# A stick-breaking attention layer on eight cores: value products two heads behind, splits behind the work they held up, and a new order of the first loads

## The chip, the cores and the metric

The kernel runs on the 8 cores of one Trainium2 chip, in one launch. The metric is the device time in microseconds (us) of the slowest core. Each core computes 128 of the 1024 rows of the output and reads all weights itself; the cores exchange nothing.

## What is computed

One layer: stick-breaking attention, then a SwiGLU feed-forward part, each between two RMS norms and added to its input. Everything is float32. Cut to what matters:

```python
# x: (1, 1024, 1024); 16 heads of 64; D_FF = 2816
hn = rmsnorm(x, ln_mix_pre)
q, k, v = split(hn @ w_qkv, 3)                     # w_qkv: (1024, 3072)
z = q @ k.T * 64 ** -0.5                           # per head
log_stay = where(before, log_sigmoid(-z), 0)       # before: key strictly ahead of query
log_pass = cumsum(log_stay, reverse=True) - log_stay
a = where(before, exp(log_sigmoid(z) + log_pass), 0)
x = x + rmsnorm((a @ v) @ w_o, ln_mix_post)
hn = rmsnorm(x, ln_ffn_pre)
g, u = split(hn @ w_gu, 2)
x = x + rmsnorm((silu(g) * u) @ w_down, ln_ffn_post)
```

## The kernel before

Each core holds its rows of tokens reversed, so that the reversed sum over keys becomes a running product along the free axis. A float32 product is made of three products in TensorE's faster 32-bit format: an operand is **split** into a high half (a rounding copy on ScalarE, `split_hi`, line 416, and for tokens `tokens_high`, line 428) and a low half (what is left, on VectorE, `split_lo`, line 637, and `tokens_low`, line 657), and `three` (lines 881 to 883) adds high x high, high x low and low x high in PSUM. Weights come in **units** of 128 x 1024 (512 KB) in the fixed order of `UNITS` (line 54): two units of the first quarter of values, eight of queries, key units of two heads each, the further quarters of values, the output matrix, then gate/up units `g` and down units `d` of eleven feed-forward chunks. All are loaded by SP's queue, in that order, each into one of few raw slots as soon as its last user is through (`load_unit`). A split needs its slot of high halves free (`used`).

Five engines each run a list written out by hand; semaphores join them. A wait holds up all that stands behind it on its engine.

*Start (lines 379 to 395, 446 to 495, 684 to 727, 959 to 987).* The tokens come in four pairs of 128-feature tiles; the first pair comes in two halves, the first 512 tokens through ScalarE's queue, the others through SP's. ScalarE's queue also carries the gains `gain`, which every token split needs. TensorE runs `WARM` products on constants, then `first_values(kt)` for eight feature tiles (24 products of 256 columns each), with the query units 0 to 3 between them from the fourth tile on (`q_unit`, 6 products of 512 columns), the mean squares (line 967), query units 4 to 7, and the first keys (`k_tiles(0, 0, ...)`). VectorE makes, behind the low half of the last query unit, eight operations that spread the inverse norms (line 717), two value tiles, and then the low half of the first key unit.

*Attention (TensorE lines 1042 to 1063, ScalarE 525 to 539, VectorE 779 to 802).* Sixteen heads in four blocks of four (`QUARTER`). In its turn for head e TensorE makes the key tiles of head e + 2 (`k_tiles(p + 1, h, ...)`, three products of 512 columns for each of eight feature tiles), the scores of head e (`scores`, two halves of the keys, each waiting for `k_lo`), the transposes of the weights of head e - 1 (`weights_transpose`), and the products of weights and values of an earlier head (`weigh_values`, line 1024, eight products). In every fourth turn the value tiles of the next quarter follow (`v_tile`). For a head ScalarE makes two sigmoids of each half of the scores, the high half of the transposed weights (`weights_high`, which waits until the products of the head before are through) and the high half of the keys (`k_high`, line 506). VectorE makes the running product (`scan`, line 753), scales the keys (line 682), multiplies the weights (line 758), makes the low half of a weight unit in the heads of `SPLITS` (0, 1, 2, 4, 5, 8, 9), the low half of the keys (`k_low`, line 739), the low half of the transposed weights (line 746), and sums the products of an earlier head (`head_sum`, which waits for them). In these heads `split_lo` stands ahead of `k_low`, for both heads of a pair:

```python
weigh(e)
if e in SPLITS:
    split_lo(INDEX[SPLITS[e]])
k_low(p + 1, h)
```

*Feed-forward entry (TensorE lines 1082 to 1144, VectorE 815 to 862).* After the last output product TensorE runs `WARM_FFN` transposes of a constant, transposes the gated tokens in two chunks of 512 features (line 1089), and makes gate and up products of the first chunk (`gate_up(0, ...)`, line 1107). For each of the four units it makes the products with the tokens' high halves and then with their low halves, waiting for the latter in the first and third unit. `hidden_transpose` and `down` of a chunk follow one chunk behind. VectorE makes the low halves of units `FFN0 + 2` and `+ 3`, of the tokens (line 836), of `FFN0 + 4` to `+ 7` (line 841), then for each chunk the gating (lines 848 and 853), three splits, the low half of the hidden values (line 858) and three splits.

## Time and profile before

| | |
|---|---|
| median of 3 runs | 399.89 us (389.56 to 400.33) |
| the profiled execution's time | 388.62 us |
| its span, slowest core (core 1) | 386.8 us (383.8 to 386.8 over the cores) |
| TensorE busy on core 1 | 358.4 us (93%) |
| VectorE busy | 289.2 us (75%) |
| ScalarE busy | 207.3 us (54%) |
| loads | 57.68 MB read, 150 GB/s over the span |
| mean granted TensorE clock | core 1: 0.996, core 5: 0.986, core 7: 0.985 |

The span reaches from the first to the last instruction of one core in one execution; the time of that execution holds also what lies around it. In the rows further down PE is TensorE, DVE VectorE, ACT ScalarE, POOL GpSimd, SP the engine that issues most loads. A row of a timeline gives the start, the duration, engine, line, operation, and in brackets how long the engine stood idle before it and what released it. Products are pipelined: rows of neighbours overlap, and the step from start to start is what one costs.

### The profile page before, as it was taken

The page shows a single profiled execution, that of the slowest core. Times are in us where ns is not written, and L with a number is a line of the kernel's source. Part 1 is how long each engine was busy: PE and PEld are TensorE (multiplying, and loading weights), DVE is VectorE, ACT ScalarE, POOL GpSimd, SP SyncE. Part 2 cuts the span into 40 slices and gives each one's busy share as a digit, 9 for nine tenths or more (in the row PEclk, how much of TensorE's full clock was granted, in tenths as well). Part 3 has the DMA queues.
Part 4 walks back from the last instruction along what each step waited for, and adds up shares of the span by engine and source line. Part 5 has one row for each costly group of instructions (what it writes and reads, how often), then busy time and mean ns, then how long its engine had stood idle before and what let it go on. Part 6 is the DMA issues. An engine that isn't in the chain of part 4 may idle for free.

```text
span 386.8 us, 5280 instructions; the slowest of 8 cores (383.8 to 386.8 us)
## 1 busy us (share of the span) xinstructions
PE 358.4 (93%) x2035; PEld 305.3 (79%) x2035; DVE 289.2 (75%) x414; ACT 207.3 (54%) x316; POOL 11.7 (3%) x20
## 2 busy tenths in 40 slices
PE   4799989979999989999989999989968999999993
PEld 1799968858999868999868999865656888888872
DVE  0799367698972597962597951589879999999973
ACT  1986366556241555341555331455568776777741
POOL 3000202000000000000000000000010000000000
PEclk9999999999999999999999999999999999999998
DMA  7994341021102020002020000699999999999801
GB/s 193 327 276 182 117 158 56 0 74 38 53 10 100 2 89 22 0 9 102 2 79 30 2 20 36 219 219 318 298 323 345 346 328 304 347 343 348 288 0 55
DMA packets 19609, 58.54 MB, mean 151 GB/s; under 512 B 1920, under 2 KB 6272, under 8 KB 19584
## 3 DMA queue, kind: packets, MB, share of 16 engines
q1 hardware_dynamic: 18768, 57.15, 45.4%
q10 hardware_dynamic: 816, 1.05, 1.2%
q8 instruction: 16, 0.26, 0.3%
q14 instruction: 9, 0.07, 0.1%
HBM read 57.68 MB, written 0.52 MB: 150 GB/s over the span
## 4 chain that ended last, share of the span: by engine, by line
PE 48%; issue 24%; DVE 17%; ACT 6%; DMA 2%; POOL 1%; POOLq 0%; ACTq 0%; DVEq 0%
PE bank L881 11%; PE bank L883 11%; PE bank L882 11%; DVE stay L753 5%; PE bank L1024 3%; PE bank L1012 3%; PE bank L918 2%; DMA gain<-in_mix_pre 2%; PE bank L920 2%; PE bank L919 2%; ACT A L514 2%; ACT stay L512 2%; DVE kk L739 2%; DVE A L758 2%; DVE w_lo L637 2%
## 5 line engine op out<-in xcount | busy, mean ns | idle before, releaser
L881 PE MATMUL bank<-w_hi,hnT_hi 128*128 128x256 f32 (+1 forms) x208 | 61.0, 293 | 0.0
L882 PE MATMUL bank<-w_lo,hnT_hi 128*128 128x256 f32 (+1 forms) x208 | 60.6, 291 | 0.0
L883 PE MATMUL bank<-w_hi,hnT_lo 128*128 128x256 f32 (+1 forms) x208 | 60.6, 291 | 0.0
L881 PE MATMUL bank<-hnT_hi,w_hi 128*128 128x512 f32 x128 | 51.1, 399 | 1.2 <-DVE w_lo L637 1.2
L637 DVE TENSOR_TENSOR w_lo_f<-raw_f,w_hi 128x1024 fp32r<-128x1024 f32 x42 | 49.1, 1219 | 1.7 <-ACT w_hi L416 1.6
L883 PE MATMUL bank<-hnT_hi,w_lo 128*128 128x512 f32 x128 | 50.0, 391 | 0.0
L882 PE MATMUL bank<-hnT_lo,w_hi 128*128 128x512 f32 x128 | 50.0, 390 | 0.0
L753 DVE TENSOR_TENSOR_SCAN stay<-stay,diag_one 128x1024 f32<-128x1024 f32 x16 | 36.6, 2289 | 17.0 <-ACT A L514 16.9
L506 ACT ACTIVATE kk<-k_tmp 64x512 fp32r<-64x512 f32 x32 | 20.2, 632 | 42.6 <-DVE k_tmp L682 42.4
L416 ACT ACTIVATE w_hi<-raw_f 128x1024 fp32r<-128x1024 f32 x42 | 41.7, 1052 | 1.0 <-PE bank L883 0.9
L883 PEld LDWEIGHTS bank<-w_hi,hnT_lo 128*128 128x128 f32 x208 | 39.8, 191 | 0.7
L881 PEld LDWEIGHTS bank<-w_hi,hnT_hi 128*128 128x128 f32 x208 | 39.8, 191 | 0.6
L882 PEld LDWEIGHTS bank<-w_lo,hnT_hi 128*128 128x128 f32 x208 | 39.8, 191 | 0.6
L416 ACT ACTIVATE w_hi<-raw 128x1024 fp32r<-128x1024 f32 x34 | 35.2, 1056 | 8.6 <-PE bank L883 6.0
L674 DVE SCALAR_TENSOR_TENSOR V<-bank,rstd,V 128x128 fp32r<-128x128 f32 x64 | 18.4, 343 | 27.3 <-ACT V L444 27.3
L444 ACT ACTIVATE V<-bank,rstd 128x256 fp32r<-128x256 f32 x32 | 14.3, 476 | 41.9 <-PE bank L883 29.0
L1107 PE MATMUL bank<-w_hi,hT_hi 128*128 128x512 f32 x88 | 35.4, 402 | 0.0
L637 DVE TENSOR_TENSOR w_lo<-raw,w_hi 128x1024 fp32r<-128x1024 f32 x22 | 26.7, 1217 | 4.4 <-ACT w_hi L416 4.4
L512 ACT ACTIVATE stay<-bank 128x512 f32<-128x512 f32 x32 | 19.3, 604 | 18.6 <-PE bank L999 18.4
L881 PEld LDWEIGHTS bank<-hnT_hi,w_hi 128*128 128x128 f32 x128 | 24.1, 188 | 5.9 <-DVE w_lo L637 1.6
L1107 PE MATMUL bank<-w_hi,hT_lo 128*128 128x512 f32 x88 | 27.3, 391 | 1.3 <-DVE hT_lo L836 1.3
L883 PEld LDWEIGHTS bank<-hnT_hi,w_lo 128*128 128x128 f32 x128 | 24.0, 188 | 5.2
(115 smaller groups left out, 707.8 us busy)
## 6 DMA issues: line engine op xcount, KB each, us to landing
raw_f<-in_units SPq DMA_DIRECT2D x42, 512.0 KB, 13.0
raw<-in_units SPq DMA_DIRECT2D x39, 512.0 KB, 4.4
raw_e<-in_units SPq DMA_DIRECT2D x14, 512.0 KB, 14.5
x_in<-in_xT SPq DMA_DIRECT2D x3, 1024.0 KB, 13.2
raw_h<-in_units SPq DMA_DIRECT2D x2, 512.0 KB, 6.5
raw<-in_units SPq DMA_DIRECT2D x2, 256.0 KB, 7.5
x_in<-in_xT ACTq DMA_DIRECT2D x1, 512.0 KB, 8.1
x_in<-in_xT SPq DMA_DIRECT2D x1, 512.0 KB, 9.2
```

The costliest lines, as they stand in the source:

```text
L416: nc.scalar.activation(w_hi(n), raw_at(n), ACT.Copy).then_inc(w_hi_ready, 1)
L444: nc.scalar.activation(v_parts(t)[0], v_bank(q, t), ACT.Copy, scale=rstd[:, t:t + 1]).then_inc(v_hi, 1)
L506: copy = nc.scalar.activation(kk[OWN[h], p % 2, h, cols(c)], k_tmp[OWN[h], c, :], ACT.Copy)
L512: nc.scalar.activation(stay[:, e % 2, 1 + c * HALF:1 + (c + 1) * HALF], ZB[c][:, :], ACT.Sigmoid, scale=-Z_SCALE)
L637: nc.vector.tensor_tensor(w_lo(n), raw_at(n), w_hi(n).bitcast(F32), ALU.subtract).then_inc(w_lo_ready, 1)
L674: low = nc.vector.scalar_tensor_tensor(out=lo[:, r], in0=v_bank(q, t)[:, r], scalar=rstd[:, t:t + 1], in1=hi[:, r].bitcast(F32), op0=ALU.m ...
L753: nc.vector.tensor_tensor_scan(run, run, diag_one[:, :], 0.0, ALU.mult, ALU.add).then_inc(scan_done, 1)
L881: nc.tensor.matmul(dst, a_hi_, b_hi, start=start, stop=False)
L882: nc.tensor.matmul(dst, a_hi_, b_lo, start=False, stop=False)
L883: return nc.tensor.matmul(dst, a_lo_, b_hi, start=False, stop=stop)
L1012: mm = nc.tensor.transpose(TB[b][:, i * P:(i + 1) * P], A[:, e % 2, k * P:(k + 1) * P], ident[:, :])
L1107: mm = nc.tensor.matmul(GUB[f % 2][:, :], tok[:, kt, :], w[:, cols(i)], start=first, stop=last)
```

## The change

1. The first 512 tokens go through SP's queue, as its first load; ScalarE's queue begins with the gains. `WARM` goes from 9 to 13.
2. The split of the first key unit stands ahead of the wait for the inverse norms on ScalarE, and ahead of the eight spreading operations on VectorE.
3. In an attention turn the products of weights and values are those of head e - 2, in the third and fourth turn of a block, behind two key tiles; in the second and third turn they no longer stand at the end with head e - 1. Those of head 12 go behind the first output product.
4. In the second head of a pair `k_low` stands ahead of the split of a weight unit.
5. At the feed-forward entry VectorE splits two units instead of four ahead of the first gating; the two others follow it, and five splits instead of three stand behind the first hidden low half. TensorE makes all first gate products with high halves first, then those with low halves (`first_gate_up`). `WARM_FFN` goes from 16 to 28, and four more transposes of a constant stand behind the first chunk.

```diff
--- before.py
+++ after.py
@@ -23,8 +23,8 @@
 P = 128
 D = 1024
 SEQ = 1024
-WARM = 9
-WARM_FFN = 16
+WARM = 13
+WARM_FFN = 28
 KT = D // P
 NT = SEQ // P
 HALF = 512
@@ -377,6 +377,7 @@
                 sp.dma_start(raw_at(n), units[n]).then_inc(raw_in[raw_of(n)], 16)
 
             every = slice(0, NT)
+            load_x(0, slice(0, NT // 2), x_pair[0])
             sp.dma_start(raw[:, 0, v_cols(0)], units[0, :, v_cols(0)]).then_inc(v_first, 16)
             load_x(0, slice(NT // 2, NT), x_late)
             sp.dma_start(raw[:, 0, v_cols(1)], units[0, :, v_cols(1)]).then_inc(raw_in[0], 16)
@@ -443,8 +444,6 @@
                     act.wait_ge(av_done, QUARTER * q)
                 nc.scalar.activation(v_parts(t)[0], v_bank(q, t), ACT.Copy, scale=rstd[:, t:t + 1]).then_inc(v_hi, 1)
 
-            act.dma_start(x_in[:, 0, 0:NT // 2, :, :].rearrange("p t k c -> p t (k c)"),
-                          xT[0:NT // 2, :, 0:2 * P].rearrange("t p c -> p t c")).then_inc(x_pair[0], 16)
             act.dma_start(gain[:, :], g_mix_pre).then_inc(gain_in, 16)
 
 
@@ -478,11 +477,9 @@
             square(7)
             for kt in range(4, KT):
                 split_hi(INDEX["q", kt])
+            split_hi(INDEX["k", 0])
             act.wait_ge(rstd_done, 1)
-            for t in range(4):
-                v_high(0, t)
-            split_hi(INDEX["k", 0])
-            for t in range(4, 6):
+            for t in range(6):
                 v_high(0, t)
             act.wait_ge(q_part, KT)
             for c in range(2):
@@ -712,14 +709,12 @@
             nc.vector.tensor_scalar_add(ms[:, 0:NT], MSB[:, 0:NT], EPS).then_inc(ms_done, 1)
             split_lo(INDEX["q", 6])
             split_lo(INDEX["q", 7])
+            split_lo(INDEX["k", 0])
             dve.wait_ge(rstd_done, 1)
             for t in range(NT):
                 nc.vector.tensor_scalar(spread[:, t * P:(t + 1) * P], ident[:, :], 0.0, rstd[:, t:t + 1],
                                         ALU.mult, ALU.add).then_inc(spread_done, 1)
-            for t in range(2):
-                v_low(0, t)
-            split_lo(INDEX["k", 0])
-            for t in range(2, NT):
+            for t in range(NT):
                 v_low(0, t)
 
             for b in range(2):
@@ -788,9 +783,12 @@
                     scan(e)
                 k_scale(p + 1, h)
                 weigh(e)
+                if h:
+                    k_low(p + 1, h)
                 if e in SPLITS:
                     split_lo(INDEX[SPLITS[e]])
-                k_low(p + 1, h)
+                if not h:
+                    k_low(p + 1, h)
                 if e % QUARTER == QUARTER - 1:
                     head_sum(e - 1)
                     weights_low(e)
@@ -835,10 +833,10 @@
                 dve.wait_ge(m_hi, c + 1)
                 nc.vector.tensor_tensor(hT2_lo[:, 4 * c:4 * c + 4, :], four(TB[c][:, :]),
                                         hT2_hi[:, 4 * c:4 * c + 4, :].bitcast(F32), ALU.subtract).then_inc(m_lo, 1)
-            n = FFN0 + 8
+            n = FFN0 + 6
             mean_of_halves(NORM_X2, 1)
-            for m in range(FFN0 + 4, FFN0 + 8):
-                split_lo(m)
+            split_lo(FFN0 + 4)
+            split_lo(FFN0 + 5)
             dve.wait_ge(*inverse_ready(NORM_X2))
             inv = rstd[:, NORM_X2:NORM_X2 + 1]
             for f in range(NCH):
@@ -857,9 +855,10 @@
                 dve.wait_ge(h_hi, f + 1)
                 nc.vector.tensor_tensor(hidT_lo[:, f % 2, :, :], four(TB[f % 2][:, 0:CHUNK]),
                                         hidT_hi[:, f % 2, :, :].bitcast(F32), ALU.subtract).then_inc(h_lo, 1)
-                for m in range(min(n + 3, end), min(n + 6, end)):
+                later = n + (6 if f else 8)
+                for m in range(min(n + 3, end), min(later, end)):
                     split_lo(m)
-                n = min(n + 6, end)
+                n = min(later, end)
 
             dve.wait_ge(gain_out_in, 16)
             for c in range(2):
@@ -1042,14 +1041,17 @@
             for e in range(HEADS - 2):
                 p, h = divmod(e, 2)
                 first = 3 if h else (6, 4, 5)[e] if e < 3 else 4
-                k_tiles(p + 1, h, range(0, first))
+                if e % QUARTER >= 2:
+                    k_tiles(p + 1, h, range(0, 2))
+                    weigh_values(e - 2)
+                    k_tiles(p + 1, h, range(2, first))
+                else:
+                    k_tiles(p + 1, h, range(0, first))
                 scores(e)
                 k_tiles(p + 1, h, range(first, 6))
                 if e % QUARTER:
                     weights_transpose(e - 1)
                 k_tiles(p + 1, h, range(6, KT))
-                if 0 < e % QUARTER < QUARTER - 1:
-                    weigh_values(e - 1)
                 if e % QUARTER == QUARTER - 1:
 
                     q = (e + 1) // QUARTER
@@ -1063,6 +1065,7 @@
                         v_tile(q, t)
 
             out_project(0)
+            weigh_values(HEADS - 4)
             weights_transpose(HEADS - 3)
             scores(HEADS - 2)
             out_project(1)
@@ -1088,6 +1091,30 @@
                     k = 4 * c + i
                     mm = nc.tensor.transpose(TB[c][:, i * P:(i + 1) * P], x2g[:, k * P:(k + 1) * P], ident[:, :])
                 mm.then_inc(m_full, 1)
+                if c == 0:
+                    for _ in range(4):
+                        nc.tensor.transpose(ZB[1][:, 0:P], ident[:, :], ident[:, :])
+
+            def first_gate_up():
+
+                for u in range(GU_UNITS):
+                    n = INDEX["g", 0, u]
+                    pe.wait_ge(*low_ready(n))
+                    if u % 2 == 0:
+                        pe.wait_ge(m_hi, u // 2 + 1)
+                    for i in range(2):
+                        kt = 2 * u + i
+                        nc.tensor.matmul(GUB[0][:, :], hT2_hi[:, kt, :], w_hi(n)[:, cols(i)], start=(kt == 0), stop=False)
+                        nc.tensor.matmul(GUB[0][:, :], hT2_hi[:, kt, :], w_lo(n)[:, cols(i)], start=False, stop=False)
+                for u in range(GU_UNITS):
+                    n = INDEX["g", 0, u]
+                    if u % 2 == 0:
+                        pe.wait_ge(m_lo, u // 2 + 1)
+                    for i in range(2):
+                        kt = 2 * u + i
+                        mm = nc.tensor.matmul(GUB[0][:, :], hT2_lo[:, kt, :], w_hi(n)[:, cols(i)], start=False,
+                                              stop=(kt == KT - 1))
+                    mm.then_inc(g_part, 1)
 
             def gate_up(f, us):
                 for u in us:
@@ -1096,10 +1123,8 @@
                     if u == 0 and f >= 2:
                         pe.wait_ge(hid_done, f - 1)
 
-                    parts = [(hT2_hi, m_hi, (w_hi(n), w_lo(n))), (hT2_lo, m_lo, (w_hi(n),))]
-                    for j, (tok, ready, ws) in enumerate(parts):
-                        if f == 0 and u % 2 == 0:
-                            pe.wait_ge(ready, u // 2 + 1)
+                    parts = [(hT2_hi, (w_hi(n), w_lo(n))), (hT2_lo, (w_hi(n),))]
+                    for j, (tok, ws) in enumerate(parts):
                         for i in range(2):
                             kt = 2 * u + i
                             for w in ws:
@@ -1128,7 +1153,7 @@
                     three(YB[c][:, :], hidT_hi[:, f % 2, u, :], hidT_lo[:, f % 2, u, :], w_hi(n)[:, cols(c)],
                           w_lo(n)[:, cols(c)], f == 0 and u == 0, f == NCH - 1 and u == FT - 1).then_inc(d_part, 1)
 
-            gate_up(0, range(GU_UNITS))
+            first_gate_up()
             for f in range(1, NCH):
                 gate_up(f, range(0, 2))
                 hidden_transpose(f - 1)
```

## Rows read from the trace of the kernel before

**Rows 1.** TensorE's waits on core 1, whole span: total us, times, longest us

```profile
core 1 of [0, 1, 2, 3, 4, 5, 6, 7], span 386.8 us
...
PE bank L1024 <- DVE AT L746: 4.5, 4, 1.3
...
PE bank L998 <- DVE kk L739: 2.5, 3, 1.8
PE bank L1089 <- DVE x2g L831: 2.3, 2, 1.5
...
PE bank L881 <- DVE w_lo L637: 1.2, 1, 1.2
```

**Rows 2.** Timeline, core 1, start: start us, us, engine, line, operation, [idle before <-releaser]

```profile
2.75 4.02 PE L957 MATMUL bank<-diag_one 128*128 128x512 bf16 x9 [2.75 <-POOL diag_one L609]
...
10.19 0.72 ACT L428 ACTIVATE hnT_hi<-x_in,gain 128x512 fp32r<-128x512 f32 x1 [6.90 <-DMA gain<-in_mix_pre]
...
12.44 0.58 PE L918 MATMUL bank<-w_hi,hnT_hi 128*128 128x256 f32 x1 [5.67 <-DVE w_lo L650]
...
26.36 1.06 ACT L416 ACTIVATE w_hi<-raw 128x1024 fp32r<-128x1024 f32 x1 [1.67 <-DMA raw<-in_units]
...
27.46 1.22 DVE L637 TENSOR_TENSOR w_lo<-raw,w_hi 128x1024 fp32r<-128x1024 f32 x1
...
31.02 0.40 PE L881 MATMUL bank<-w_hi,hnT_hi 128*128 128x512 f32 x1
```

**Rows 3.** DMA queues, core 1, 1.7 to 5 us: packets, MB, engines' share

```profile
q1 hardware_dynamic: 134, 0.25, 53.8%
q10 hardware_dynamic: 181, 0.19, 31.2%
```

**Rows 4.** Timeline, core 5, the second query unit

```profile
core 5 of [0, 1, 2, 3, 4, 5, 6, 7], span 386.4 us
...
27.64 1.23 DVE L637 TENSOR_TENSOR w_lo<-raw,w_hi 128x1024 fp32r<-128x1024 f32 x1 [0.49 <-ACT w_hi L416]
...
29.92 0.40 PE L881 MATMUL bank<-w_hi,hnT_hi 128*128 128x512 f32 x1
```

**Rows 5.** Timeline, core 1, last query units and first key split

```profile
48.30 0.39 PE L881 MATMUL bank<-w_hi,hnT_hi 128*128 128x512 f32 x1
...
51.12 1.21 DVE L637 TENSOR_TENSOR w_lo<-raw,w_hi 128x1024 fp32r<-128x1024 f32 x1
```

**Rows 6.** Timeline, core 1, first attention block, second and third head

```profile
83.07 1.27 ACT L506 ACTIVATE kk<-k_tmp 64x512 fp32r<-64x512 f32 x2 [2.56 <-DVE k_tmp L682]
...
84.09 1.22 DVE L637 TENSOR_TENSOR w_lo<-raw,w_hi 128x1024 fp32r<-128x1024 f32 x1
...
85.34 1.39 DVE L739 TENSOR_TENSOR kk<-k_tmp,kk 64x512 fp32r<-64x512 f32 x2
...
86.78 0.50 PE L998 MATMUL bank<-kk,q_hi 128*128 128x512 f32 x1 [1.81 <-DVE kk L739]
```

**Rows 7.** Timeline, core 1, second attention block, the same place

```profile
143.10 1.39 DVE L739 TENSOR_TENSOR kk<-k_tmp,kk 64x512 fp32r<-64x512 f32 x2
...
144.54 0.50 PE L998 MATMUL bank<-kk,q_hi 128*128 128x512 f32 x1 [0.33 <-DVE kk L739]
```

**Rows 8.** Timeline, core 1, entry of the feed-forward part

```profile
278.25 1.91 PE L1083 MATMUL bank<-ident 128*128 128x128 f32 x16
...
288.81 4.62 DVE L637 TENSOR_TENSOR w_lo_f<-raw_f,w_hi 128x1024 fp32r<-128x1024 f32 x4
...
305.72 0.42 DVE L858 TENSOR_TENSOR hidT_lo<-bank,hidT_hi 128x256 fp32r<-128x256 f32 x1
...
306.70 0.39 PE L881 MATMUL bank<-w_hi,hidT_hi 128*128 128x512 f32 x1
```

**Rows 9.** Core 7, feed-forward entry: a stretch (PEclk third from the end), a timeline row

```profile
281.80:288.60 6.80, 6.26 (x17) 4.38 (x16) 4.62 (x7) 5.72 (x9) 1.43 (x1) 0.50 1.01 346
...
287.01 4.62 DVE L637 TENSOR_TENSOR w_lo_f<-raw_f,w_hi 128x1024 fp32r<-128x1024 f32 x4
```

## The prediction

> **What bounds the kernel now.** I read TensorE's waits first, then the timelines of the places where the longest of them stand, and the other cores last. The profiled execution has a span of 386.8 us on its slowest core, core 1 [rows 1], inside a time of 388.62 us, so 1.8 us lie around the span. The median of the three runs shown is 399.89 us, 11.3 above this execution; the lowest, 389.56, is near it. I make the sum against 388.62.
>
> TensorE is the engine to watch: outside the waits named below it never stands still, and an edit is worth what it takes from a wait of TensorE that nothing else replaces. The diff touches 5.7 us before the first product [rows 2], 4.5 in four waits of the products of weights and values, 2.5 in three waits of the scores, 1.2 before the first key tile, and at the entry of the feed-forward part 2.3 before two transposes [rows 1], with smaller ones behind them. So some 16 us are in reach, and the question for each is what is late next.
>
> **The start.** ScalarE makes its first high half at 10.19, released by the gains, which share a queue with half a megabyte of tokens ahead of them; TensorE's first product follows at 12.44 [rows 2], 2.25 us later through three operations. After the change the gains are alone on ScalarE's queue and the tokens are first on SP's. What must arrive is 0.52 MB of tokens and 0.26 MB of weights. Both queues together moved 0.44 MB from 1.7 to 5 us [rows 3]; at that rate, 133 KB per us, 0.78 MB are there at 1.7 + 5.9 = 7.6, and high half, low half and weights, partly overlapped with the arrival, put the first product near 8.5 to 9. The nine warm-up products took 4.02 us from 2.75 [rows 2], 0.43 us of spacing, so thirteen end near 8.5: they cost between nothing and some tenths, and I take nothing, because TensorE waits for data later anyway.
>
> That later wait is the point. The order of bytes on SP's queue behind the first tokens is unchanged and so is their sum, so later transfers land when they did. ScalarE already waits 1.67 us for the second query unit and starts on it at 26.36; VectorE's low half of it runs from 27.46 to 28.68 [rows 2]. TensorE comes to its products at 31.02, so it can be earlier by 31.0 - 28.7 = 2.3 us on core 1, however early it starts: the 3.9 us at the front shrink to 2.3. On core 5 the same two rows are 28.87 and 29.92: only 1.0 us [rows 4]. Core 5 has a span of 386.4, so it becomes the last core at 385.4, and the slowest core gains 386.8 - 385.4 = 1.4 us. Bounds: 0 if the transfers decide wholly, 3.9 if they come earlier as a whole. I take 1.4. Of the queues: SP issues one transfer more ahead of all its others, ScalarE one less; both issues lie before any transfer's arrival.
>
> **The first key split.** TensorE waits 1.21 us for the key unit's low half, which ran from 51.12 to 52.33 behind eight operations for the inverse norms and two value tiles [rows 1, 5]. After the change its high half needs only that the sixth query unit has been used, since it takes that unit's slot; the seventh starts at 48.30 [rows 5], so the high half runs from 48.5 to 49.5, the low half from 49.6 to 50.8, and TensorE, which had to stand still for 1.2 us before 52.4, is through with its queries at 51.2 and goes on at once. The eight operations and the value tiles come 2.2 us later on VectorE, but TensorE asks for their results only behind five key tiles (3.5 us). Gain 1.2, bounds 1.0 and 1.2.
>
> **The attention.** In the first block, VectorE splits a weight unit at 84.09 and makes the second key low half at 85.34, and the scores' second half, waiting 1.81 us, starts at 86.78, right behind it [rows 6]. With the low half ahead of the split it can start when ScalarE's copy ends, 83.07 + 1.27 = 84.34: 1.0 us earlier. The products' move alone frees nothing here, since the low half is what ends last. In the second block the low half is at 143.10 and the scores wait only 0.33 for it [rows 7]; there the 1.3 us wait of the products (the longest of the four in rows 1) stands before it. The two edits need each other: the products two heads behind find their weights ready, so TensorE reaches the scores 1.3 earlier, and the low half one split (1.2) earlier leaves it about 0.3 to wait: 1.0 again. The third block repeats it. What is queued behind the products now: VectorE's sum of a head waits for them, and VectorE reaches it behind the low half and the split, at 84.3 + 1.4 + 1.2 = 86.9; ScalarE's next high weights wait for them too, behind the sigmoids of the scores' second half, so after 85.8. The products stand three key tiles (nine products at 0.23, the spacing in rows 4) and half of the scores ahead of 85.0, the time at which TensorE began to wait for the low half, so they end by 82.4. Both have over 3 us of cover; if it were gone, every such head would lose what is missing. Behind the last key tile the products trade places with two output products; the first of these waits for the same key scaling as before, so the end of attention moves by 0.1 at most. Three blocks: 3.0 us, bounds 0 (VectorE as late by another step) and 7.0 (both waits of rows 1 gone whole).
>
> **The feed-forward entry.** The first gate products no longer wait for low halves of tokens between them. But then VectorE decides. Its four splits run from 288.81 to 293.4 and behind them it works without a pause to the second hidden low half at 305.72 to 306.14 [rows 8]. The change orders the same work differently: two splits, the gating near 291.1 instead of 293.35, three splits, the first hidden low half, five splits, and the second gating comes when it came before. No split falls away, it only moves. The first down products gain 2.2 us, the second ones cannot start before 306.14, against 306.70 [rows 8]: 0.5 us remain, and from there TensorE has no wait to lose. I take 0.5, bounds -2.0 (below) and 0.9. The warm-up: sixteen transposes took 1.91 us from 278.25 [rows 8], so twenty-eight end at 281.6, within the 1.5 us that TensorE then waited (the longer of two, 2.3 in all [rows 1]); four more, 0.48, fit the other wait, 0.8. They cost nothing at the full clock, and at half of it 28 x 0.24 = 6.7 us instead of 3.4, so 3.3 at worst.
>
> What the clock does here is seen on core 7: granted 0.50 from 281.80 to 288.60 [rows 9], after the warm-up and the short gaps, while core 1, behind the same transposes, has a mean granted clock of 0.996 over its whole span. The Trainium skill, "TensorE: Matmul & The Clock Gate", Part 4: PE-mode transpose, says that transposes do not count as activity for the clock as products do. By that rule the added transposes keep no clock up, and the sum would be that of the clock rival below; core 7 bears it out, core 1 does not.
>
> **Sum.** 1.4 + 1.2 + 3.0 + 0.5 = 6.1 us: 388.62 - 6.1 = 382.5 us, 1.6% faster. Against the median shown the same 6.1 us would give 393.8.
>
> **The rivals.**
> Start hidden: the transfers decide on the last core, and the first term is 0. For it: the 1.67 us wait for a transfer; against: 2.3 us of slack on core 1. 4.7 us, 383.9.
> Start in full: without two queues mixing, early transfers come sooner and the whole 3.9 us at the front last. For it: only 0.44 MB in the first 3.3 us [rows 3]; against: the sum of bytes is the same. 8.6 us, 380.0.
> Clock: the clock falls at the entry on a late core. At 0.50, 17 products filled the 6.8 us [rows 9], so of the 24 of the first gate 7 come after it at 0.23: the gate ends near 290.3 on core 7, its sigmoid near 291, while VectorE, whose splits there start at 287.01 [rows 9], has two done at 289.3. It then idles some 2 us where before it split. The last term is -2.0: 3.6 us, 385.0.
> Slower: SP's queue alone is slow. It moved 0.25 MB in the 3.3 us [rows 3], 76 KB per us, the other queue the rest. If tokens and first weights, 1.31 MB, all go at 76 instead of 133 KB per us, they take 17.2 instead of 9.8 us, the query low half comes 7.4 later, at 36.1, and TensorE is 5.1 behind the old schedule; 4.7 come back later: 389.0. It decides from some 1.2 MB at that rate; against it, the same queue later keeps ScalarE fed with one wait of 1.67 us up to 26.36 [rows 2].
>
> **How the numbers follow.** Forecast 0.44, start in full 0.22, start hidden 0.17, clock 0.12, slower 0.05. For an execution like the profiled one the range is 379.5 to 385.2. The runs shown differ by more than the change: a median like that of before would be 393.8. Which of the two a new set of runs gives, the profile cannot say, so the whole range goes from 379.5 to 394.5. A difference of 2%, about what a measurement of this kernel can tell from no change, is 7.8 us, a time of 380.8: reached by start in full (0.22) and a small part of the forecast (0.05): 0.27. Slower by over 2% would need more than the slow queue gives: 0.02. Within: 0.71.
>
> **What would show it.** Right: first product near 8.5 to 9; TensorE waiting twice before the second query unit, whose low half is still near 28.7; no wait at the first key tile; no wait before products of weights and values in the blocks, and 0.3 to 1.8 us left before the scores of each third head; second down products right behind VectorE's low half. Wrong: a query low half that moves with the first product; sums of heads that wait for the products; a granted clock of 0.50 with VectorE idle before the first gating.

## The result, and the profile after

The changed kernel takes 383.96 us as the median of six runs (383.16 to 422.02), the kernel before, run beside it, 394.69 of six (388.82 to 400.33); the ratio is 0.9856 with a 95% interval of 0.9831 to 0.9881, so 1.4% faster, less than 2%. Some executions of either kernel (by its time, the 399.89 us shown before the change is one) take some 10 us and more longer, with a lower granted clock on part of the cores from about 282 us on; the ratio leaves them out, and an experiment that had only such is read from its trace, ahead of 282 us or on the other cores. The profiled execution takes 383.19 us with a span of 381.4 on its slowest core, core 0, against 388.62 and 386.8: 5.4 us less, where the sum said 6.1.

TensorE's waits on core 0 after the change (us in total, times, longest) answer to [rows 1]:

```profile
core 0 of [0, 1, 2, 3, 4, 5, 6, 7], span 381.4 us
engine line waited for: us in total, times, longest us
PE bank L997 <- DVE kk L734: 3.5, 3, 2.0
...
PE bank L880 <- DVE w_lo L634: 2.1, 2, 1.1
PE bank L917 <- DVE hnT_lo L654: 1.7, 2, 1.1
PE bank L1035 <- DVE k_tmp L679: 1.3, 1, 1.3
...
PE bank L880 <- DVE hidT_lo L856: 0.5, 1, 0.5
PE bank L1092 <- DVE x2g L829: 0.5, 2, 0.3
```

The products of weights and values, 4.5 us in [rows 1], are gone from the list. The scores (L997, before L998) wait longer than before, 3.5 instead of 2.5 us. The wait for the first key split is gone too: the two of L880 are both in the query phase. New is an output product (L1035) that waits 1.3 us.

The timeline of the same core, at the places of [rows 2, 5, 6, 7, 8]:

```profile
core 0 of [0, 1, 2, 3, 4, 5, 6, 7], span 381.4 us
...
2.75 5.65 PE L956 MATMUL bank<-diag_one 128*128 128x512 bf16 x13 [2.75 <-POOL diag_one L606]
...
7.92 0.60 PE L917 MATMUL bank<-w_hi,hnT_hi 128*128 128x256 f32 x1
...
26.30 1.06 ACT L417 ACTIVATE w_hi<-raw 128x1024 fp32r<-128x1024 f32 x1 [3.56 <-DMA raw<-in_units]
...
27.39 1.22 DVE L634 TENSOR_TENSOR w_lo<-raw,w_hi 128x1024 fp32r<-128x1024 f32 x1 [2.11 <-ACT w_hi L417]
...
28.67 0.50 PE L880 MATMUL bank<-w_hi,hnT_hi 128*128 128x512 f32 x1 [1.14 <-DVE w_lo L634]
...
41.56 0.61 PE L966 MATMUL bank<-one,sq_sum 128*128 128x1 f32 x5
...
47.42 1.23 DVE L634 TENSOR_TENSOR w_lo<-raw,w_hi 128x1024 fp32r<-128x1024 f32 x1 [1.55 <-ACT w_hi L417]
...
48.56 0.39 PE L882 MATMUL bank<-w_hi,hnT_lo 128*128 128x512 f32 x1
48.79 0.41 PE L880 MATMUL bank<-hnT_hi,w_hi 128*128 128x512 f32 x1
...
65.58 0.39 PE L997 MATMUL bank<-kk,q_hi 128*128 128x512 f32 x1
...
80.63 1.39 DVE L734 TENSOR_TENSOR kk<-k_tmp,kk 64x512 fp32r<-64x512 f32 x2 [0.20 <-ACT kk L503]
82.07 0.50 PE L997 MATMUL bank<-kk,q_hi 128*128 128x512 f32 x1 [1.96 <-DVE kk L734]
...
124.01 0.39 PE L997 MATMUL bank<-kk,q_hi 128*128 128x512 f32 x1
...
140.21 0.50 PE L997 MATMUL bank<-kk,q_hi 128*128 128x512 f32 x1 [0.77 <-DVE kk L734]
...
181.25 0.39 PE L997 MATMUL bank<-kk,q_hi 128*128 128x512 f32 x1
...
238.48 0.39 PE L997 MATMUL bank<-kk,q_hi 128*128 128x512 f32 x1
...
273.24 3.22 PE L1086 MATMUL bank<-ident 128*128 128x128 f32 x28
...
300.71 0.41 DVE L856 TENSOR_TENSOR hidT_lo<-bank,hidT_hi 128x256 fp32r<-128x256 f32 x1
301.19 0.50 PE L880 MATMUL bank<-w_hi,hidT_hi 128*128 128x512 f32 x1 [0.54 <-DVE hidT_lo L856]
```

The first product starts at 7.92 instead of 12.44, yet the second query unit still waits for its transfer until 26.30, and TensorE gets to it at 28.67. (That wait is this core's: on cores 1, 6 and 7 it is 0.15 to 0.4 us instead of 1.14, and cores 2 to 5 have none there.) The first key split is done at 48.65 and its tile follows at 48.79 without a wait. The rows of L997 at 65.58, 124.01, 181.25 and 238.48 are the first scores of each group of four heads, so they bound the three attention blocks. In the trace of before, on its slowest core, the same rows are these:

```profile
core 1 of [0, 1, 2, 3, 4, 5, 6, 7], span 386.8 us
...
43.79 1.06 PE L967 MATMUL bank<-one,sq_sum 128*128 128x1 f32 x9
...
69.32 0.39 PE L998 MATMUL bank<-kk,q_hi 128*128 128x512 f32 x1
...
127.39 0.39 PE L998 MATMUL bank<-kk,q_hi 128*128 128x512 f32 x1
...
185.53 0.39 PE L998 MATMUL bank<-kk,q_hi 128*128 128x512 f32 x1
...
243.72 0.39 PE L998 MATMUL bank<-kk,q_hi 128*128 128x512 f32 x1
```

The differences of these rows, slowest core against slowest core, give the budget in us. (The last two lines use, besides, the tail's scores, 249.39 and 259.39 before, 244.15 and 254.36 after, and the token transposes, 281.71 and 276.70.)

| stretch | before | after | gain | forecast |
|---|---|---|---|---|
| up to the sums of squares (start) | 43.79 | 41.56 | 2.2 | 1.4 |
| to the first scores (first key split) | 25.53 | 24.02 | 1.5 | 1.2 |
| first block | 58.07 | 58.43 | -0.4 | 1.0 |
| second block | 58.14 | 57.24 | 0.9 | 1.0 |
| third block | 58.19 | 57.23 | 1.0 | 1.0 |
| tail, head 13 to head 14 | 10.00 | 10.21 | -0.2 | -0.1 to 0 |
| token transposes to the second chunk's down products | 24.99 | 24.49 | 0.5 | 0.5 |

Together 5.5; behind that, 0.1 is lost again. One line is wrong in sign: the first block. In it the scores' second half starts at 82.07 - 65.58 = 16.5 us into the block, against 86.78 - 69.32 = 17.5 before [rows 6]: the 1.0 us was won. It is lost right behind, as the stretches of core 0 show (us, then each engine's busy time with its instructions; the granted clock, PEclk, is third from the end):

```profile
core 0: us, PE busy (x) PEld busy (x) DVE busy (x) ACT busy (x) POOL busy (x), PEclk, DMA share, GB/s
78.00:83.28 5.28, 3.32 (x15) 2.38 (x14) 5.03 (x7) 2.79 (x5) 0.00 (x0) 1.00 0.00 0
83.28:86.69 3.41, 3.41 (x13) 3.02 (x12) 2.48 (x7) 2.58 (x5) 0.00 (x0) 0.50 0.44 154
86.69:90.00 3.31, 3.31 (x19) 2.84 (x19) 3.31 (x3) 0.86 (x2) 0.00 (x0) 1.00 0.02 5
```

Shortly after the wait of 1.96 us, TensorE's granted clock falls to 0.50 (1.2 of 2.4 GHz) for 3.41 us: 13 products there, where the next 3.31 us at full clock hold 19. Cores 0, 1, 3, 4 and 5 show this fall between 82.0 and 83.3, and their first block takes 58.4 to 58.5 us; cores 2, 6 and 7 do not, though they wait as long (1.97 us), and take 57.1. The fall costs 1.3 us.

### The profile page after: what moved, and what is told of

Same layout as the page of the kernel before. It is cut to its first block, busy times and chain, and to the rows that moved or that the text cites. A ratio compares the mean times of both kernels' runs of the same rounds, so it can differ in the third digit from the quotient of the medians.

```text
span 381.4 us, 5320 instructions; the slowest of 8 cores (379.4 to 381.4 us)
## 1 busy us (share of the span) xinstructions
PE 360.7 (95%) x2055; PEld 306.7 (80%) x2055; DVE 289.7 (76%) x414; ACT 207.7 (54%) x316; POOL 11.7 (3%) x20
## 4 chain that ended last, share of the span: by engine, by line
PE 45%; issue 25%; DVE 14%; ACT 7%; DMA 4%; SPq 3%; POOL 1%; POOLq 0%; DVEq 0%; ACTq 0%
PE bank L880 11%; PE bank L882 11%; PE bank L881 11%; DVE stay L748 5%; DMA raw<-in_units 4%; PE bank L1011 3%; PE bank L1023 3%; ACT A L511 2%; ACT stay L509 2%; DVE kk L734 2%; SPq L377 2%; ACT kk L503 2%; DVE AT L741 2%; DVE k_tmp L679 1%; PE bank L1035 1%
## 5 line engine op out<-in xcount | busy, mean ns | idle before, releaser
L880 PE MATMUL bank<-w_hi,hnT_hi 128*128 128x256 f32 (+1 forms) x208 | 61.1, 294 | 2.1 <-DVE w_lo L634 2.1
L880 PE MATMUL bank<-hnT_hi,w_hi 128*128 128x512 f32 x128 | 51.5, 403 | 0.0
L503 ACT ACTIVATE kk<-k_tmp 64x512 fp32r<-64x512 f32 x32 | 20.2, 631 | 41.5 <-DVE k_tmp L679 41.3
L880 PEld LDWEIGHTS bank<-w_hi,hnT_hi 128*128 128x128 f32 x208 | 39.8, 191 | 3.0 <-DVE w_lo L634 2.5
L882 PEld LDWEIGHTS bank<-w_hi,hnT_lo 128*128 128x128 f32 x208 | 39.8, 191 | 0.7
L881 PEld LDWEIGHTS bank<-w_lo,hnT_hi 128*128 128x128 f32 x208 | 39.8, 191 | 0.6
L1132 PE MATMUL bank<-w_hi,hT_hi 128*128 128x512 f32 x80 | 32.3, 404 | 0.9 <-DVE w_lo_f L634 0.9
L880 PEld LDWEIGHTS bank<-hnT_hi,w_hi 128*128 128x128 f32 x128 | 24.4, 190 | 4.6 <-DVE w_lo L634 0.2
L518 ACT ACTIVATE AT<-bank 128x512 fp32r<-128x512 f32 x32 | 17.5, 598 | 19.2 <-PE bank L1011 19.2
```

The costliest lines, as they stand in the source:

```text
L503: copy = nc.scalar.activation(kk[OWN[h], p % 2, h, cols(c)], k_tmp[OWN[h], c, :], ACT.Copy)
L518: nc.scalar.activation(AT[:, 4 * b:4 * b + 4, 0, :], four(TB[b][:, :]), ACT.Copy).then_inc(a_hi, 1)
L880: nc.tensor.matmul(dst, a_hi_, b_hi, start=start, stop=False)
L881: nc.tensor.matmul(dst, a_hi_, b_lo, start=False, stop=False)
L882: return nc.tensor.matmul(dst, a_lo_, b_hi, start=False, stop=stop)
L1132: mm = nc.tensor.matmul(GUB[f % 2][:, :], tok[:, kt, :], w[:, cols(i)], start=first, stop=last)
```

## The experiments

Each experiment starts from the changed kernel. A block is the time between the first scores of two groups of four heads.

**Filling the wait.** Eight products on constants, whose result is not used, stand in the wait between the halves of the scores of head 2.

```diff
                 for c in range(2):
+                    if e == 2 and c == 1:
+                        pe.wait_ge(sig_done, 2 * (e - 1) + c + 1)
+                        for _ in range(8):
+                            nc.tensor.matmul(ZB[c][:, :], diag_one[:, 0:P], diag_one[:, 0:HALF], start=True, stop=True)
                     pe.wait_ge(k_lo, 2 * p + c + 1)
```

> The changed kernel, with eight products on constants (128x512, 0.21 us each, 1.7 us in all) put into the 2.0 us that TensorE waits between the two halves of the scores of head 2. They write the bank that the second half then overwrites, so nothing computed changes. Theory A (the wait lets the clock fall: five of eight cores show a granted clock of 0.5 for 3.4 us from 82 to 83 us, and these five are the slowest at 380.4 to 381.4 us, the other three at 379.4 to 379.6): no core falls there, the five lose their 1.7 us, all spans lie at 379.3 to 380.0 and the time is about 1.6 us under the changed kernel's, near 382.0. Rival B (the fall has to do with something else, the transposes before or the density of work): the fall stays on some cores, and the time stays within 0.3 us of 383.5.

No core shows the fall near 82 us, and the block takes 57.1 us on all eight. Theory A holds for the clock and the block. Cores 0, 1, 6 and 7 have spans of 379.4 to 381.0; the two longest, 380.7 and 381.0, lie above its 380.0.

**Filling it with transposes.** The same place, sixteen transposes of the constant identity instead.

```diff
...
+                        for _ in range(16):
+                            nc.tensor.transpose(ZB[c][:, 0:P], ident[:, :], ident[:, :])
```

> As the experiment with eight products on constants in the wait between the two halves of the scores of head 2, but with sixteen transposes of a constant 128 x 128 tile (0.12 us each, 1.9 us in all) in that wait. Theory A (transposes hold the clock like products): no granted clock of 0.50 near 82 us on any of 8 cores, the first attention block takes 57.1 us on all of them. Theory B (transposes are no activity to the clock): it falls for 3.4 us near 82 us on some 5 of the 8 cores, and the block takes 58.4 there.

Core 0, timeline and then a stretch:

```profile
79.51 1.91 PE L994 MATMUL bank<-ident 128*128 128x128 f32 x16
81.64 0.50 PE L1001 MATMUL bank<-kk,q_hi 128*128 128x512 f32 x1 [0.22 <-DVE kk L734]
```

```profile
core 0: us, PE busy (x) PEld busy (x) DVE busy (x) ACT busy (x) POOL busy (x), PEclk, DMA share, GB/s
...
82.00:85.40 3.40, 3.40 (x21) 2.89 (x20) 3.07 (x7) 2.86 (x5) 0.00 (x0) 1.00 0.26 83
```

Again no fall on any core, 57.1 us on all, and 382.14 us, 1.05 below the changed kernel's profiled execution. The transposes held the clock as products did. The Trainium skill, "TensorE: Matmul & The Clock Gate", Part 4: PE-mode transpose, says that transposes do not count as activity in the same way. By that rule this block would have taken 58.4 us on some cores; the measurement differs from it here, and decides.

**Real work in the wait.** Key tiles of the next pair are taken ahead of the scores of heads 2, 6 and 10.

```diff
-                first = 3 if h else (6, 4, 5)[e] if e < 3 else 4
+                first = 3 if h else (6, 4, 8)[e] if e < 3 else 5 if e in (6, 10) else 4
...
-                k_tiles(p + 1, h, range(6, KT))
+                k_tiles(p + 1, h, range(max(first, 6), KT))
```

> The changed kernel, with all eight key tiles of the next head ahead of the scores of head 2 (instead of five) and five instead of four ahead of those of heads 6 and 10, so that key tiles fill the waits before the scores (2.0, 0.8 and 0.7 us). Theory A (TensorE bounds the blocks, waits are pure loss, and the clock falls in the first of them): the clock stays, 1.7 us, the first block loses 1.3 to 2.0 us of wait and each of the two others 0.7: 3.5 to 5 us under the changed kernel, near 379. Rival B (VectorE bounds the blocks; a wait filled here comes back before the next products): only the clock's 1.7 us remain, near 382.

381.12 and 381.40 us, between theory A's 379 and rival B's 382. The blocks take 57.2, 56.5 and 56.5 us, without a fall on any core. In the second and third block the tiles are worth 0.7 each, as theory A has it. In the first they give the 1.3 of the clock and no more: the scores' second half starts at the same 16.5 us into the block, held by the key's low half, and the wait goes to the next products of weights and values, 0.5 and 1.3 us.

**The old order of the key's low half.** Behind the split again, with the products moved.

```diff
-                if h:
-                    k_low(p + 1, h)
                 if e in SPLITS:
                     split_lo(INDEX[SPLITS[e]])
-                if not h:
-                    k_low(p + 1, h)
+                k_low(p + 1, h)
```

> The changed kernel with the key low halves behind the splits again in all heads, the products still two heads behind. Measured from the first scores of one block to those of the next (blocks of the changed kernel on cores whose clock did not fall: 57.1, 57.2, 57.2 us; of the kernel before: 58.1, 58.1, 58.2). Theory A (the forecast: the two edits need each other; the moved products alone free nothing, because the low half ends last): 58.1 to 58.3 in all three blocks. Rival B (the products' move has a gain of its own): 57.5 to 57.8 in the second and third. The wait before the second half of the scores of head 2 grows from 2.0 to about 3.1 us, so the clock falls there on at least as many cores as in the changed kernel (five of eight).

387.11 us. Core 0, whose clock does not fall:

```profile
65.30 0.39 PE L994 MATMUL bank<-kk,q_hi 128*128 128x512 f32 x1
...
82.75 0.50 PE L994 MATMUL bank<-kk,q_hi 128*128 128x512 f32 x1 [2.92 <-DVE kk L734]
...
123.39 0.39 PE L994 MATMUL bank<-kk,q_hi 128*128 128x512 f32 x1
...
181.53 0.39 PE L994 MATMUL bank<-kk,q_hi 128*128 128x512 f32 x1
```

Its first two blocks take 58.09 and 58.14 us, as before the change and as theory A has it: the products' move alone gives nothing, it only joins two waits into one of 2.92. Six of the eight cores fall to 0.50 behind it.

**The old place of the products.** Behind the next key tiles again, with the low half ahead; the tail is the old one too.

```diff
-                if e % QUARTER >= 2:
-                    k_tiles(p + 1, h, range(0, 2))
-                    weigh_values(e - 2)
-                    k_tiles(p + 1, h, range(2, first))
-                else:
-                    k_tiles(p + 1, h, range(0, first))
+                k_tiles(p + 1, h, range(0, first))
...
+                if 0 < e % QUARTER < QUARTER - 1:
+                    weigh_values(e - 1)
...
             out_project(0)
-            weigh_values(HEADS - 4)
```

> The changed kernel with the products of weights and values back at the end of the turn of the head after theirs, the key low halves still ahead of the splits. Theory A: the first block keeps its whole gain, 57.1 us, since there the low half alone decided; the second and third keep only the 0.3 us that the scores waited, 57.8. The idle time of the first block is cut in two by the products again (some 0.8 us before them, 0.8 before the scores), and the clock falls on no core there; if it does not fall, it is the one long wait of 2.0 us that the move of the products made, and not the order on VectorE, that costs the clock. Rival B: the products' place makes no difference, 57.1 in all blocks.

383.08 us, one run, against 383.19. Core 0 again:

```profile
65.34 0.39 PE L997 MATMUL bank<-kk,q_hi 128*128 128x512 f32 x1
...
81.84 0.50 PE L997 MATMUL bank<-kk,q_hi 128*128 128x512 f32 x1 [0.91 <-DVE kk L734]
...
122.46 0.39 PE L997 MATMUL bank<-kk,q_hi 128*128 128x512 f32 x1
...
179.98 0.39 PE L997 MATMUL bank<-kk,q_hi 128*128 128x512 f32 x1
```

The first two blocks take 57.12 and 57.52 us, the third 57.54: theory A is right for the first, and for the others the value lies between its 57.8 and rival B's 57.1. In the first the second half of the scores starts 16.5 us into the block, as with the moved products, and the joint wait is split again: on none of eight cores does the clock fall near 82. So the low half alone gives 1.0 us in the first block and 0.6 in the others. The products' move adds 0.3 in each of these two, and costs 0.2 in the tail and, where the clock falls behind the joint wait, 1.3.

**Tiles with the products in their old place.** The edit of the tiles and that of the old place together.

```diff
-                first = 3 if h else (6, 4, 5)[e] if e < 3 else 4
-                if e % QUARTER >= 2:
-                    k_tiles(p + 1, h, range(0, 2))
-                    weigh_values(e - 2)
...
+                first = 3 if h else (6, 4, 8)[e] if e < 3 else 5 if e in (6, 10) else 4
+                k_tiles(p + 1, h, range(0, first))
...
```

> The changed kernel with more key tiles ahead of the scores of heads 2, 6 and 10 (eight, five, five), and the products of weights and values back in their old places, the tail too. Theory A (the products' move gives nothing by itself, but puts the wait where key tiles can fill it): with the products back their own waits of 0.8 to 1.3 us stay and no tile covers them, blocks 57.1, 57.1 and 57.1 to 57.5 us, time 382 to 383, 1 to 2 us above the 380.9 of the version with tiles and moved products. Theory B (the low half of the key alone matters, the products' place never does): blocks 57.2, 56.5 and 56.5 as there, 380.5 to 381.2 us.

Both theories fall: 385.47 to 386.80 us in three runs, slower than without the tiles. TensorE's waits on core 0 have

```profile
PE bank L1023 <- DVE AT L741: 6.5, 5, 2.0
```

The tiles remove the scores' wait, but the products of weights and values wait 2.0 us at the longest instead of 1.3 [rows 1], and three cores fall to 0.50 near 87 us. The blocks of core 0 take 58.3, 57.8 and 57.9 us. So these tiles need the move: it puts the wait where they can fill it. Their number was chosen for that wait; with the products in their old place the scores of heads 6 and 10 have no wait to fill, and three more tiles put the scores' second half of head 2 back to 17.5 us into the block. Fewer tiles in the old place were not tried.

**Tiles with the moved products, and the old tail.**

```diff
+            weigh_values(HEADS - 4)
             out_project(0)
-            weigh_values(HEADS - 4)
```

The pair is exchanged, on top of the tile edit, so that products stand ahead of the output product that waits.

> The run with key tiles ahead of the scores of heads 2, 6 and 10, and with the products of head 12 ahead of the first output product again (the changed kernel put them behind it, where TensorE waits 1.3 us for a key scaling). Theory A: blocks of 57.2, 56.5, 56.5 us, no fall of the clock in the first block, and from the scores of head 13 to those of head 14 10.0 us instead of 10.2: 2.4 us under the changed kernel, 380.9 for an execution like the profiled one. Rival B: the last 0.2 do not come back, 381.1.

380.92 us, median of four runs (380.54 to 381.84); the ratio to the kernel before, beside it at 388.0 and 389.35, is 0.9807 (0.975 to 0.9863), so a difference of 2% lies within the interval. The spans are 377.3 to 378.9. It is the fastest version here, in every run below the changed kernel's lowest of 383.16. Blocks on core 0: 57.2, 56.5, 56.5; head 13 to head 14 takes 10.0 again, so the tail's 0.2 comes from the order at its head, as theory A has it.

**The first key split undone.** Its high half behind four value tiles, its low half behind the inverse norms and two value tiles, as before.

```diff
-            split_hi(INDEX["k", 0])
             act.wait_ge(rstd_done, 1)
...
+            split_hi(INDEX["k", 0])
+            for t in range(4, 6):
...
-            split_lo(INDEX["k", 0])
             dve.wait_ge(rstd_done, 1)
...
+            split_lo(INDEX["k", 0])
+            for t in range(2, NT):
```

> The changed kernel with the first key unit split behind the inverse norms again. Theory A: from the mean squares to the first scores 25.5 us as before the change, instead of 24.0; a wait of 1.2 us before the first key tile. The forecast had 1.2 for it and the traces show 1.5, so the other 0.3 must lie behind the key tiles. Rival B: 25.2, and the 0.3 are from something else.

385.26 us. On core 0 the sums of squares start at 41.42 and the first scores at 66.95: 25.5 us, against 24.0 with the change. TensorE's only wait in that stretch is the old one, 1.2 us for the low half:

```profile
48.43 0.39 PE L886 MATMUL bank<-w_hi,hnT_lo 128*128 128x512 f32 x1
50.02 0.50 PE L884 MATMUL bank<-hnT_hi,w_hi 128*128 128x512 f32 x1 [1.21 <-DVE w_lo L636]
```

The term is 1.5 us, as theory A has it, and the rows show the 0.3 beside the idle time. From the last query product to the first key product it is 1.59 us here and 0.23 with the change (48.56 to 48.79 above), so 1.36 are lost: the idle time counts from the end of a product, 0.39 behind its start, while the next could start after 0.23. And the first five key tiles behind the wait take 3.58 us instead of 3.44.

**The start undone.** The tokens on ScalarE's queue ahead of the gains, nine warm-up products.

```diff
-WARM = 13
+WARM = 9
...
-            load_x(0, slice(0, NT // 2), x_pair[0])
...
+            act.dma_start(x_in[:, 0, 0:NT // 2, :, :].rearrange("p t k c -> p t (k c)"),
+                          xT[0:NT // 2, :, 0:2 * P].rearrange("t p c -> p t c")).then_inc(x_pair[0], 16)
             act.dma_start(gain[:, :], g_mix_pre).then_inc(gain_in, 16)
```

> The changed kernel with the old start: first tokens on ScalarE's queue ahead of the gains, nine warm-up products. Theory A (the forecast: transfers decide the end of the stage, so of 3 to 4 us at the first product about 2 remain at the mean squares on the slowest core): mean squares of the last core near 43.5 us instead of 41.6, the cores 2 to 3 us apart instead of 0.8, time 1.4 to 2.2 us over the changed kernel's. Rival B (start in full): 3.5 us over. Rival C (hidden): no difference over 0.4 us.

The sums of squares start at 39.8 to 43.2 us over the cores, against 40.8 to 41.6 with the change: 1.6 us on the slowest core, as theory A has it, but only 0.7 in the mean (41.8 and 41.1). The times, 383.46 and 383.67 us, are 0.3 and 0.5 above the changed kernel's profiled execution, no more than rival C has: one core falls near 82 us here, five there. As an estimate, without any fall the changed kernel's slowest core would stand near 380.3, as with the transposes in the wait; the slowest core here, which does not fall, stands at 381.7.

How much of this is the execution? Over all traces the last core's sums of squares start at 41.5 to 42.8 us in the twelve kernels with the new start, 42.0 in the mean, and at 43.2 and 43.8 us in the two with the old one. So the start is worth some 1.4 us on the slowest core, and 0.6 in the mean of all cores (41.9 against 41.3).

**The feed-forward entry undone**, then in two parts: the old number of transposes (sixteen, none between the groups) with the new order, and the old order of splits and gate products with the new transposes.

```diff
-WARM_FFN = 28
+WARM_FFN = 16
...
-                if c == 0:
-                    for _ in range(4):
-                        nc.tensor.transpose(ZB[1][:, 0:P], ident[:, :], ident[:, :])
```

```diff
-            n = FFN0 + 6
+            n = FFN0 + 8
-            split_lo(FFN0 + 4)
-            split_lo(FFN0 + 5)
+            for m in range(FFN0 + 4, FFN0 + 8):
+                split_lo(m)
...
-            first_gate_up()
+            gate_up(0, range(GU_UNITS))
```

> The changed kernel with the old feed-forward entry: sixteen transposes and none between, gate products in the old order, four splits ahead of the first gating and three behind. Theory A (the forecast: VectorE decides from the second hidden low half on): from the transposes of the gated tokens to the first down product 16.4 us instead of 14.5, to the first down product of the second chunk 25.0 instead of 24.5, time 0.3 to 0.6 us over the changed kernel's; on some cores the clock falls to 0.5 there, as before the change. Rival B (the first 2 us last): 2 us over. Rival C (the added transposes keep nothing): no fall of the clock on any core, or as many with as without them.

> The changed kernel with sixteen warm-up transposes at the feed-forward entry as before (28 in the change) and without the four between the two groups of token transposes; the order of splits and gate products stays the changed one. Theory A (the added transposes hold the clock there): a granted clock of 0.50 for 3.4 us or more between 275 and 285 us on 2 or 3 of the 8 cores, as in the kernel before (3) and with the whole old entry (2), and on those cores 16 to 17 us from the token transposes to the first down products instead of 14.4. Theory B (transposes do nothing for the clock; the new order of the work is what keeps it up): no fall on any core, 14.4 us everywhere, time as the changed kernel's, 383 to 384.

> The changed kernel with the feed-forward entry's old order: VectorE splits four units ahead of the first gating, TensorE takes the first gate products unit by unit; the 28 and 4 transposes stay. Theory A (the forecast's term): the second chunk's down products come 24.9 to 25.0 us behind the token transposes instead of 24.5, a loss of 0.4 to 0.5 us that stays to the end; the first down products come at 16.4 instead of 14.4, which costs nothing; no clock fall there. Theory B (VectorE makes up for it, the term is nothing): 24.5 us.

The token transposes and the clock at the entry lie ahead of 282 us. With the whole old entry cores 0 and 7 fall to 0.50 at 277.6 and 275.5 us. With sixteen transposes and the new order core 4 does:

```profile
core 4: us, PE busy (x) PEld busy (x) DVE busy (x) ACT busy (x) POOL busy (x), PEclk, DMA share, GB/s
...
276.78:280.20 3.42, 3.12 (x10) 2.64 (x11) 3.42 (x5) 2.17 (x4) 0.00 (x0) 0.50 0.95 317
```

That is one core where two or three were expected, and it costs less than expected: its first down products come 14.9 us behind the token transposes, not 16 to 17. But its second ones come at 24.9 instead of 24.5, so the fall takes about as much as the whole term. One core of eight alone does not show what the transposes do; the counts below do. With the old order and the new transposes no core falls. Core 4 of that kernel:

```profile
276.22 0.66 PE L1092 MATMUL bank<-ident,x2g 128*128 128x128 f32 x4 [0.23 <-DVE x2g L829]
...
292.65 0.50 PE L880 MATMUL bank<-w_hi,hidT_hi 128*128 128x512 f32 x1 [0.54 <-DVE hidT_lo L856]
...
301.24 0.39 PE L880 MATMUL bank<-w_hi,hidT_hi 128*128 128x512 f32 x1
```

The first down products come after 16.4 us instead of 14.4, the second after 25.0 instead of 24.5. The new order is worth 0.5 us, and the 2.0 at the first products are given back at the second, as the forecast had it.

**Counts of the clock.** Over all these traces, the fall near 82 us shows on 19 of 48 cores in the six kernels with the 2.0 us wait unfilled, on 6 of 8 with the wait of 2.9, and on 0 of 40 in the five where it is filled or split. In the kernel with tiles and the products in their old place, the 2.0 us wait stands before the products, some 4 us later, and 3 of 8 cores fall behind it. The kernel before, with 1.8 to 1.9 us before the scores, has no fall on eight cores. It also has the old start, and of the 19 only one is among the eight cores with the old start and the 2.0 us wait, against 18 of 40 with the new start. So part of the difference to the kernel before may come from the new start; that was not separated. The split against the joint wait, 0 of 8 and 18 of 40, is compared under the new start alone. At the feed-forward entry it shows on 6 of 24 cores with sixteen transposes (three kernels, before among them) and on 0 of 88 with twenty-eight and four (eleven kernels, one of them with the old order).

## Why the prediction was right in part

- **The point and its base.** The sum was set against the profiled execution of 388.62 us, with 6.1 us off. The difference held to within 0.7: 5.4 between the profiled executions, 1.4% between the runs of both, where 6.1 is 1.6%. That is partly luck: start and key split gave 1.1 us more than their terms in this pair of executions, attention and tail 1.7 less. But the median shown was 399.89, and beside it a point of 382.5 says 4.3%, three times what the change does. This step failed: the forecast saw that 6.1 us off that median gives 393.8 and still gave the other number. A time forecast as a single number has to stand beside the time that it will be compared with; 0.9856 of 399.89 is 394.1.
- **The attention, the term that was wrong.** The forecast said that "the two edits need each other", 1.0 us in each of three blocks. The low half comes 1.0 us earlier in the first block, as worked out, and alone it gives 1.0, 0.6 and 0.6 (the experiment with the old place of the products). The products' move gives nothing alone, and 0.3 beside the low half in the second and third block: it frees the products' own waits, and the scores take these over. Its price was not in the sum: one wait of 2.0 us in the first block, behind which the clock falls on part of the cores and takes back 1.3. The clock was looked for only at the feed-forward entry. In the second and third block the wait left before the scores is 0.77 and 0.74 us, where the forecast had about 0.3. Measured: 1.5 of 3.0 us.
- **The start** gave 2.2 us between the two slowest cores and 1.6 in the experiment; over all traces it is some 1.4, the forecast's size, though not for its reason. The step was right on core 0 that the transfer of the second query unit holds it back: its high half starts at 26.30 on core 0, at 26.36 before on core 1 [rows 2], so of the 4.5 us between their first products 28.67 against 31.02, 2.3, are left. On cores 2 to 5 other waits, ahead of that unit, hold TensorE longer. That core 5 would stay last [rows 4], from which the 1.4 was worked out, was wrong: with the change its sums of squares are the earliest of all, at 40.78 us.
- **The first key split** was mis-sized: 1.5, above both its bounds, 1.0 and 1.2. The term took the idle time for the whole price of the wait, and left out the 0.3 that products lose around it.
- **The feed-forward entry** was right in mechanism and size, 0.5 us by VectorE's second low half. The clock rival there did not come: with the added transposes no core of 88 falls there, with sixteen 6 of 24 do, so the rule that transposes keep no clock up, on which that rival and its worst case stood, did not hold here.
- **The tail** lost 0.2 where 0.1 was the limit: the first output product waits 1.28 us for the key scaling, and the products that could have run meanwhile now stand behind it.
- **The rivals.** Start hidden, start in full and a slow queue alone are all refuted by the 2.3 us: some of the 4.5 at the front stays, not all. That the measured median, 383.96, is the number of start hidden, 383.9, is an accident: what was lost was lost in the attention, not at the start.

## What to carry to other kernels

When two waits of TensorE become one, price the joint wait by the clock too, not only by its length, and look for independent work that can stand in it; here the same move was worth nothing alone, while a key tile in its wait brought 0.7 us in each of two blocks. A wait costs somewhat more than its idle time, 1.5 us for 1.2 here. Take the parts apart before crediting any: here the moved products gave nothing by themselves, the reorder of one low half 0.6 to 1.0 us a block. And put a forecast beside the time it will be compared with.

## What the runs showed of the hardware

- A wait of 2.0 us amid dense products was followed, on 19 of 48 cores, by 3.4 us at a granted clock of 0.50, which costs 1.3 us. The kernel before has a wait of 1.8 us at the same place [rows 6], and no fall on any of its eight cores in the one execution; with the 2.0 us wait the fall shows on 1 of 8 cores with the old start and on 18 of 40 with the new. What decides between cores of one execution stays open.
- Float32 transposes of a constant held the clock: 0 of 8 cores fell with sixteen of them in that wait, and 0 of 88 with the longer warm-up at the feed-forward entry, against 6 of 24 with the shorter one.
- With the changed start the granted clock reaches 1.00 at 5.4 to 8.5 us on the eight cores and stays there until 82 us, but for one fall of 3.4 us on core 3 at 17.5 (over the twelve kernels with that start, such an early fall shows on 15 of 96 cores); in the kernel before it holds from 14.0 to 18.6 us on.
